# Gate and up projections of a SwiGLU layer by Strassen's seven products, down projection in one pass, on eight cores

## The edit

Two neighbouring blocks of gate (or of up) make a "quad": a weight matrix of 4096 x 256, cut into quarters of 2048 features x 128 columns (`w11, w21` in the first unit, `w12, w22` in the second). The hidden state is cut into quarters too (512 tokens x 2048 features). Instead of eight quarter products of 16 matmuls each (N = 512) there are seven, M1 to M7. Five of them take sums of weight quarters, computed anew for each quad in bfloat16: M1, M6 and M3 on VectorE, M7 and M4 on GpSimd. Five take sums of hidden-state quarters, computed once in `hsum_dve`. Afterwards ScalarE copies M5 and M2 out of PSUM, and VectorE makes the four results with eight sums of 128x512. Four blocks are left in the old way, 82 go by quads (82 steps, gate and up in turn). Gated blocks are written to memory (`ascr`); after the last quad all 86 are read back, and the down projection runs in one pass over 78 blocks, in chunks of up to six, then over the last eight as before. The partial sums that went to memory and back twice are left.

```diff
-GROUPS = [26, 26, 26, 8]
-G0 = [0, 26, 52, 78]
-CHUNKS = [7, 7, 6, 6]
-K0 = [0, 7, 14, 20]
+NREG = 4
+NQ = NFB - NREG
+JL = NFB - 8
+CHUNK0 = [(32, 6), (38, 6), (44, 6), (50, 6), (56, 6), (62, 6), (68, 4), (0, 6), (6, 6), (12, 6), (18, 6), (24, 6), (30, 2),
+          (72, 6)]
+CHUNK1 = CHUNK0[7:13] + CHUNK0[:7] + CHUNK0[13:]
+NCH = 14
...
+    def hsum(n):
+        return A(R2 + HS[n] * 16384, 8192, BF16).rearrange("p (k n) -> p k n", n=512)
+    HS = {"M5": 0, "M2": 1, "M1": 2, "M6": 3, "M7": 4}
+    WS = {"M1": 0 * 8192 + 4096, "M6": 1 * 8192 + 4096, "M3": 2 * 8192 + 4096, "M4": 3 * 8192 + 4096, "M7": 4 * 8192}
+    def wsum(n):
+        return A(R1 + WS[n], 2048, BF16)
...
+    def act_at(b):
+        return 2048 * b if b < 72 else MB + 2048 * (b - 72)
+    def act_blk(b):
+        return A(act_at(b), 1024, BF16)
+    W2 = [A(147456 + 6144 * i, 3072, BF16) for i in range(4)]
...
-        for j in range(3):
-            f1_dve(e, j, j, 1, 2 * j + 1)
+        hsum_dve(e, "M5")
+        f1_dve(e, 0, 0, 1, 1)
+        for b in range(8):
+            e.wait_ge(x1_out[b].sem, 16 * 4)
+        hsum_dve(e, "M2")
+        f1_dve(e, 1, 1, 1, 3)
+        hsum_dve(e, "M1")
+        f1_dve(e, 2, 2, 1, 5)
+        hsum_dve(e, "M6")
+        f1_dve(e, 3, 3, 0, 7)
+        e.wait_ge(f1_pe.sem, f1_pe["used", ("fu", 1)])
+        hsum_dve(e, "M7")
+        f1_dve(e, 3, 3, 1, 1)
+    def hsum_dve(e, n):
+        t0, k0, t1, k1, op = {"M1": (0, 0, 4, 16, ALU.add), "M2": (4, 0, 4, 16, ALU.add), "M5": (0, 0, 0, 16, ALU.add),
+                              "M6": (4, 0, 0, 0, ALU.subtract), "M7": (0, 16, 4, 16, ALU.subtract)}[n]
+        if n == "M5":
+            e.wait_ge(x_d.sem, x_d["xn", 7, 3])
+            e.wait_ge(h2_a.sem, h2_a[7, 3])
+        for t in range(4):
+            e.tensor_tensor(out=hsum(n)[:, :, t * 128:(t + 1) * 128], in0=HT1[:, t0 + t, k0:k0 + 16, :],
+                            in1=HT1[:, t1 + t, k1:k1 + 16, :], op=op).then_inc(hs_d.sem, hs_d.mark(n))
...
+    ORDER = ("M5", "M2", "M1", "M6", "M3", "M7", "M4")
+    HOLDS = {"M6": "22", "M3": "12", "M7": "11", "M4": "21"}
+    def bank_of(q, n):
+        return (7 * q + ORDER.index(n) + 2) % 8
...
+    def bank_free(e, q, n):
+        if n in ("M5", "M2"):
+            e.wait_ge(q_a.sem, q_a["copy" + n, q])
+        elif n == "M1":
+            e.wait_ge(q_d.sem, q_d["g1", q])
+        elif q % 2 == 0:
+            e.wait_ge(q_a.sem, q_a["silu" + HOLDS[n], q])
+        else:
+            e.wait_ge(q_d.sem, q_d["act" + HOLDS[n], q])
...
+    def quad_units(q):
+        p, u = divmod(q, 2)
+        kind = ("fg", "fu")[u]
+        return (kind, NREG + 2 * p), (kind, NREG + 2 * p + 1)
+    def h_part(row, col):
+        return HT1[:, 4 * row:4 * row + 4, 16 * col:16 * col + 16, :]
+    def product_raw(e, bank, key, col, n):
+        ins = None
+        for k in range(16):
+            ins = e.matmul(PS[bank][:, :], lhsT=u32(key)[:, 16 * col + k, :], rhs=hsum(n)[:, k, :], start=(k == 0),
+                           stop=(k == 15))
+        return ins
+    def product_sum(e, bank, n):
+        w = wsum(n).rearrange("p (k n) -> p k n", n=128)
+        ins = None
+        for k in range(16):
+            ins = e.matmul(PS[bank][:, :], lhsT=w[:, k, :], rhs=hsum(n)[:, k, :], start=(k == 0), stop=(k == 15))
+        return ins
+    def product_part(e, bank, n, row, col):
+        w = wsum(n).rearrange("p (k n) -> p k n", n=128)
+        h = h_part(row, col)
+        ins = None
+        for k in range(16):
+            ins = e.matmul(ps4(bank), lhsT=w[:, k, :], rhs=h[:, :, k, :], start=(k == 0), stop=(k == 15))
+        return ins
+    def quad_pe(e, q):
+        j0, j1 = quad_units(q)
+        for i, n in enumerate(ORDER):
+            b = bank_of(q, n)
+            if 7 * q + i >= 8:
+                bank_free(e, *((q - 1, ORDER[i - 1]) if i else (q - 2, "M4")))
+            elif i % 2 == 0:
+                e.wait_ge(f1_d.sem, f1_d[(1, 2, 3, 3)[i // 2], (1, 1, 0, 1)[i // 2]])
+            if n == "M5":
+                e.wait_ge(*unit_ready(j1))
+            elif n == "M2":
+                e.wait_ge(*unit_ready(j0))
+            elif n in ("M7", "M4"):
+                e.wait_ge(ws_p.sem, ws_p[n, q])
+            else:
+                e.wait_ge(ws_d.sem, ws_d[n, q])
+            if q == 0 and n in HS:
+                e.wait_ge(hs_d.sem, hs_d[n])
+            if n == "M5":
+                product_raw(e, b, j1, 1, "M5").then_inc(q_pe.sem, q_pe.mark((n, q)))
+            elif n == "M2":
+                product_raw(e, b, j0, 0, "M2").then_inc(q_pe.sem, q_pe.mark((n, q)))
+            elif n == "M3":
+                product_part(e, b, n, 0, 0).then_inc(q_pe.sem, q_pe.mark((n, q)))
+            elif n == "M4":
+                product_part(e, b, n, 1, 1).then_inc(q_pe.sem, q_pe.mark((n, q)))
+            else:
+                product_sum(e, b, n).then_inc(q_pe.sem, q_pe.mark((n, q)))
...
+    def quad_act(e, q):
+        e.wait_ge(q_pe.sem, q_pe["M5", q])
+        if q > 0:
+            e.wait_ge(q_d.sem, q_d["c12", q - 1])
+        e.activation(out=TS5, in_=psum_of(q, "M5"), func=AF.Copy).then_inc(q_a.sem, q_a.mark(("copyM5", q)))
+        e.wait_ge(q_pe.sem, q_pe["M2", q])
+        if q > 0:
+            e.wait_ge(q_d.sem, q_d["c21", q - 1])
+        e.activation(out=TS2, in_=psum_of(q, "M2"), func=AF.Copy).then_inc(q_a.sem, q_a.mark(("copyM2", q)))
+        if q % 2 == 0:
+            if q >= 2:
+                e.wait_ge(q_d.sem, q_d["act21", q - 1])
+            e.wait_ge(q_d.sem, q_d["c22", q])
+            e.activation(out=SG[3], in_=psum_of(q, "M6"), func=AF.Silu).then_inc(q_a.sem, q_a.mark(("silu22", q)))
+            e.wait_ge(q_d.sem, q_d["c12", q])
+            e.activation(out=SG[1], in_=psum_of(q, "M3"), func=AF.Silu).then_inc(q_a.sem, q_a.mark(("silu12", q)))
+            e.wait_ge(q_d.sem, q_d["c11", q])
+            e.activation(out=SG[0], in_=psum_of(q, "M7"), func=AF.Silu).then_inc(q_a.sem, q_a.mark(("silu11", q)))
+            e.wait_ge(q_d.sem, q_d["c21", q])
+            e.activation(out=SG[2], in_=psum_of(q, "M4"), func=AF.Silu).then_inc(q_a.sem, q_a.mark(("silu21", q)))
+    def wsum_dve(e, q, n):
+        j0, j1 = quad_units(q)
+        a, b = ring(j0), ring(j1)
+        w11, w21, w12, w22 = a[:, 0:2048], a[:, 2048:4096], b[:, 0:2048], b[:, 2048:4096]
+        if n == "M1":
+            e.wait_ge(*unit_ready(j0))
+            e.wait_ge(*unit_ready(j1))
+        if q > 0:
+            e.wait_ge(q_pe.sem, q_pe[n, q - 1])
+        x, y, op = {"M1": (w11, w22, ALU.add), "M6": (w11, w12, ALU.add), "M3": (w12, w22, ALU.subtract),
+                    "M4": (w21, w11, ALU.subtract), "M7": (w21, w22, ALU.add)}[n]
+        e.tensor_tensor(out=wsum(n), in0=x, in1=y, op=op).then_inc(ws_d.sem, ws_d.mark((n, q)))
+    def wsum_pool(e, q, n):
+        j0, j1 = quad_units(q)
+        a, b = ring(j0), ring(j1)
+        w11, w21, w12, w22 = a[:, 0:2048], a[:, 2048:4096], b[:, 0:2048], b[:, 2048:4096]
+        if n == "M7":
+            e.wait_ge(*unit_ready(j0))
+            e.wait_ge(*unit_ready(j1))
+        if q > 0:
+            e.wait_ge(q_pe.sem, q_pe[n, q - 1])
+        x, y, op = {"M1": (w11, w22, ALU.add), "M6": (w11, w12, ALU.add), "M3": (w12, w22, ALU.subtract),
+                    "M4": (w21, w11, ALU.subtract), "M7": (w21, w22, ALU.add)}[n]
+        e.tensor_tensor(out=wsum(n), in0=x, in1=y, op=op).then_inc(ws_p.sem, ws_p.mark((n, q)))
...
+    def gate_dve(e, q, n, bank):
+        p = q // 2
+        blk, half, sg = {"11": (0, 0, 0), "12": (1, 0, 1), "21": (0, 1, 2), "22": (1, 1, 3)}[n]
+        e.wait_ge(q_a.sem, q_a["silu" + n, q - 1])
+        e.wait_ge(q_d.sem, q_d["c" + n, q])
+        e.tensor_tensor(out=ACT[2 * (p % 2) + blk][:, half * 512:(half + 1) * 512], in0=SG[sg], in1=bank,
+                        op=ALU.mult).then_inc(q_d.sem, q_d.mark(("act" + n, q)))
+    def quad_dve(e, q):
+        u = q % 2
+        p = q // 2
+        more = q + 1 < NQ
+        e.wait_ge(q_a.sem, q_a["copyM2", q])
+        e.wait_ge(q_pe.sem, q_pe["M1", q])
+        e.tensor_tensor(out=TD, in0=psum_of(q, "M1"), in1=TS5, op=ALU.subtract).then_inc(q_d.sem, q_d.mark(("d1", q)))
+        e.tensor_tensor(out=TG, in0=psum_of(q, "M1"), in1=TS2, op=ALU.subtract).then_inc(q_d.sem, q_d.mark(("g1", q)))
+        if more:
+            wsum_dve(e, q + 1, "M1")
+        e.wait_ge(q_pe.sem, q_pe["M6", q])
+        e.wait_ge(q_d.sem, q_d["g1", q])
+        e.tensor_tensor(out=TG, in0=psum_of(q, "M6"), in1=TG, op=ALU.add).then_inc(q_d.sem, q_d.mark(("g2", q)))
+        if more:
+            wsum_dve(e, q + 1, "M6")
+        e.wait_ge(q_pe.sem, q_pe["M3", q])
+        e.wait_ge(q_d.sem, q_d["g2", q])
+        e.tensor_tensor(out=psum_of(q, "M6"), in0=psum_of(q, "M3"), in1=TG, op=ALU.add).then_inc(
+            q_d.sem, q_d.mark(("c22", q)))
+        e.wait_ge(q_d.sem, q_d["c22", q])
+        e.tensor_tensor(out=psum_of(q, "M3"), in0=psum_of(q, "M3"), in1=TS5, op=ALU.add).then_inc(
```

(178 more changed lines are left out.)

212 lines of the change are left out of this document (81 added, 131 removed).

## The computation

```python
D_MODEL, D_FF, BATCH, SEQ = 4096, 11008, 4, 2048
def reference(x, ...):
        # ---- token-mixing sub-layer (parallel head groups) ----
        h = rmsnorm(x, pre_mix_g[l])
        proj = jnp.einsum('bsd,de->bse', h, w_in[l])               # (B, S, D_IN)
        u, v, gate, xr = jnp.split(proj, [D_A, 2 * D_A, 2 * D_A + D_B], axis=-1)
        y_a = gmlp_mixer(u, v, gmlp_v_norm_g[l], w_spatial[l], b_spatial[l])
        y_b = rglru_mixer(gate, xr, w_conv[l], b_conv[l], w_r[l], b_r[l],
                          w_i[l], b_i[l], lru_lambda[l])
        y = jnp.concatenate([rmsnorm(y_a, out_norm_a_g[l]),
                             rmsnorm(y_b, out_norm_b_g[l])], axis=-1)  # (B, S, D_MIX)
        y = jnp.einsum('bse,ed->bsd', y, w_out[l])
        x = x + rmsnorm(y, post_mix_g[l])
        # ---- channel-mixing sub-layer: SwiGLU ----
        h = rmsnorm(x, pre_ffn_g[l])
        gu = jnp.einsum('bsd,df->bsf', h, w_ffn_in[l])
        g, up = jnp.split(gu, 2, axis=-1)
        f = jnp.einsum('bsf,fd->bsd', jax.nn.silu(g) * up, w_ffn_out[l])
        x = x + rmsnorm(f, post_ffn_g[l])
```

## Baseline

| what | value |
| --- | --- |
| median of 3 runs | 5591.53 us |
| profiled execution | 5602.5 us, span 5601.0 us |
| PE busy | 5292.8 us (94%) |
| DVE, ACT, POOL busy | 1169.5, 1203.5, 288.5 us |
| chain that ended last | PE 86%, DMA 6%, DVE 3%, ACT 3%, issue 2% |
| matmuls of gate and up (L398, with earlier projections) | x15104, 3303.2 us |
| matmuls of the down projection (L1481) | x5504, 1191.2 us |

### Its profile

How to read it: one execution, slowest core, us unless ns; L and a number is a source line. 1 busy time by engine, 2 the same in 40 slices (tenths; PEclk the granted TensorE clock), 3 DMA queues, 4 the chain that set the end, 5 groups by cost and what they waited for, 6 DMA issues and landing times.

```text
span 5601.0 us, 62051 instructions; the slowest of 8 cores (5578.2 to 5601.0 us)
## 1 busy us (share of the span) xinstructions
PE 5292.8 (94%) x24992; PEld 2415.7 (43%) x24992; DVE 1169.5 (21%) x1785; ACT 1203.5 (21%) x1856; POOL 288.5 (5%) x444
## 2 busy tenths in 40 slices
PE   3899889999899589999999999999999999999997
PEld 1344344444344244444444444444444444444443
DVE  3443346655212420000000000001100000011006
ACT  3554357777322320000011000000000000000003
POOL 0000000000000000000000000000000000000006
PEclk8888999999999789999999999999999999999999
DMA  6676433323755864444466444436774444377859
GB/s 169 139 153 136 79 71 62 61 52 69 169 119 119 260 162 76 76 76 76 87 132 130 94 75 75 77 73 135 176 165 76 76 77 78 68 167 172 150 122 318
DMA packets 178031, 650.74 MB, mean 116 GB/s; under 512 B 48978, under 2 KB 49362, under 8 KB 134866
## 3 DMA queue, kind: packets, MB, share of 16 engines
q0 software_dynamic: 54144, 372.27, 38.9%
q1 hardware_dynamic: 123604, 274.51, 15.2%
HBM read 903.87 MB, written 115.08 MB: 182 GB/s over the span
## 4 chain that ended last, share of the span: by engine, by line
PE 86%; DMA 6%; DVE 3%; ACT 3%; issue 2%; SPq 0%; DVEq 0%; POOL 0%; ACTq 0%; POOLq 0%
PE ps L398 56%; PE ps L1481 20%; PE ps L1066 7%; PE ps L447 2%; DMA SB<-x_own 2%; DMA hscr<-SB 1%; DMA yscr<-SB 1%; DMA out<-SB 1%; DVE SB L607 1%; ACT SB L510 0%; DMA SB<-out 0%; PE ps L392 0%; DVE SB L1600 0%; DVE SB L1354 0%; PE ps L885 0%
## 5 line engine op out<-in xcount | busy, mean ns | idle before, releaser
L398 PE MATMUL ps<-SB 128*128 128x512 bf16 x15104 | 3303.2, 381 | 25.7 <-DMA SB<-hscr 20.8
L398 PEld LDWEIGHTS ps<-SB 128*128 128x128 bf16 x15104 | 1480.1, 98 | 1812.9 <-issue 85.0
L1481 PE MATMUL ps<-SB 128*128 128x512 bf16 x5504 | 1191.2, 379 | 13.3 <-DVE SB L1589 12.3
L1481 PEld LDWEIGHTS ps<-SB 128*128 128x128 bf16 x5504 | 538.4, 98 | 665.6 <-issue 18.7
L1236 ACT ACTIVATE SB<-ps 128x512 f32<-128x512 f32 x172 | 102.7, 597 | 2927.3 <-PE ps L398 2927.3
L1361 DVE TENSOR_TENSOR SB<-SB,ps 128x512 bf16<-128x512 f32 x172 | 118.3, 688 | 2588.4 <-PE ps L398 2579.4
L1066 PE MATMUL ps<-SB 128*128 128x512 bf16 x2048 | 448.1, 382 | 0.1
L447 PE MATMUL ps<-SB 128*128 128x512 bf16 x1024 | 256.2, 415 | 60.2 <-DVE SB L623 53.7
L1066 PEld LDWEIGHTS ps<-SB 128*128 128x128 bf16 x2048 | 201.6, 99 | 244.5 <-issue 7.0
L1582 DVE TENSOR_TENSOR SB<-ps,SB 128x512 f32<-128x512 f32 x128 | 88.5, 692 | 629.9 <-PE ps L1481 629.9
L392 PE MATMUL ps<-SB 128*128 128x128 bf16 x768 | 70.2, 250 | 153.8 <-DVE SB L1354 84.1
(11 more groups left out here) (117 smaller groups left out, 1883.1 us busy)
## 6 DMA issues: line engine op xcount, KB each, us to landing
SB<-w_fi POOLq DMA_DIRECT2D x172, 1024.0 KB, 7.9
SB<-w_fm POOLq DMA_DIRECT2D x48, 1024.0 KB, 14.7
fscr<-SB SPq DMA_DIRECT2D x192, 256.0 KB, 7.6
SB<-w_fo POOLq DMA_DIRECT2D x48, 896.0 KB, 9.8
SB<-w_fo POOLq DMA_DIRECT2D x48, 768.0 KB, 6.4
SB<-w_o POOLq DMA_DIRECT2D x32, 1024.0 KB, 10.4
out<-SB SPq DMA_DIRECT2D x64, 512.0 KB, 10.0
SB<-fscr SPq DMA_DIRECT2D x128, 256.0 KB, 12.4
```

What stands on the lines that cost most here:

```text
L398: ins = e.matmul(ps4(bank), lhsT=u32(key)[:, kc, :], rhs=ht[:, 4 * half:4 * half + 4, kc, :], start=(kc == 0), stop=(kc == KC - 1))
L1481: ins = e.matmul(PS[bank][:, :], lhsT=act_blk(k0 + k)[:, tg * 128:(tg + 1) * 128], rhs=u[:, k, :], start=(first and k == 0), stop=(last an ...
```

## On the chip

Run time went down by 4.4%.

| | before | after |
| --- | --- | --- |
| median | 5588.61 us | 5341.01 us |
| profiled execution, span of the slowest core | 5601.0 us | 5337.7 us |
| ratio after / before | | 0.9559, 95% interval 0.9538 to 0.9581 |

The change saves 248 us, 4.4%.

A forecast was written before the change was run, and what follows sets the result against it. The prediction took TensorE as the bound where the change acts: 5591.5 us, less 283 us of matmuls, plus 12 us for the start of the products and the return of gated blocks, gives 5320 us, range 5295 to 5385.

The forecast's parts named there:

- The bound and the saving: Gate and up projections: TensorE is the bound at about 216 ns a matmul; 82 x 16 fewer matmuls remove 283 us.
- The added work hides: In each 24.2 us step VectorE takes 14 to 16 us, GpSimd about 12.6, ScalarE under 4; neither holds TensorE back.
- The way to the other side: In the steps GpSimd, sharing with long VectorE sums, takes 14.5 us a sum; kernel ends about 5800 us; slower: 0.05.
- The start of the products: Before first product: 20 hidden-state sums, 46 us, beside ten half blocks, 69 us; with gated-block return 5 to 25 us.
- The return of the gated blocks: Before the down projection: bringing gated blocks back from memory, priced with the start of the products at 5 to 25 us.
- The step that failed: Last stage of the kernel: stays as it is, with 40 us of idle TensorE, nothing added for it.

## Afterwards

### Why the time fell by 248 us and not by 283

The forecast was 5320 us (5295 to 5385), from 283 us saved and 12 us paid; measured were 5341 us, from 283 us saved and 37 us paid.

The cause of the gain: TensorE sets the length of every step of the gate and up projections, and a step has 112 matmuls where it had 128. Steps are 24.17 us long against 27.6, and 82 of them give 283 us. With the missing product made again and all else of the change kept, the kernel took 1.0069 of the time of before, and from the first untouched block to the end 283.4 us more than with seven products: the whole gain is the product left out, and everything else of the change costs about 38 us (3602.9 us against 3565.2 us before).

- The bound and the saving. The prediction took TensorE as the bound at 216 ns for a matmul and 82 x 16 of them as saved, 283 us on the path. That held to a microsecond (283.4 us).
- The added work hides. The prediction expected VectorE at 14 to 16 us and GpSimd at 12.6 us of a step of 24.2 us. The conclusion held, with no wait of TensorE for a sum in any step; the sizes were too large. VectorE works 41% of the time, 10 us of a step, because a weight sum took 1.25 us in the mean and not 2.28 to 3, and GpSimd 39%, 9.4 us of a step, with 4.13 us for a sum and not 5.7. The 2.28 us came from a row whose operands were float32; these are bfloat16. The Trainium skill, on the page "VectorE: DVE Perf Modes", section "The perf-mode tier table (the rule you actually need)", has 1224 ns for `tensor_tensor` on 2,048 bfloat16 elements in SBUF and 2293 ns on float32: the traces agree with both, 1215 ns in the median and 2283 ns. With all five sums on VectorE the time was the same, 0.9559 of that of before, so that GpSimd has two of them makes no difference either. One size was too small: beside a sum of GpSimd a weight sum of VectorE was priced at 3 us, and where the two met, at the start of the products, it took 5.08 us. In the steps they hardly meet, which the prediction did not argue. Had all three met one, VectorE would have had some 22 of the 24.2 us to work (an estimate: 8 x 0.69 + 1.4 + 3 x 5.08), so that the margin came out as wide as it did is luck.
- The way to the other side, in which GpSimd is slowed by long sums of VectorE to 14.5 us for a sum, did not come: its longest sum took 5.03 us, against 4.06 us in the median. Where the two met they took turns, so that a sum of GpSimd waited for one sum of VectorE and not for several.
- The start of the products. It cost nothing: no wait of TensorE lies between the half blocks and the first product. The 20 sums of hidden states took 1.22 us each, 24 us, and not 46.
- The return of the gated blocks. Priced at 5 to 25 us together with the start, it cost 13 us (11 to 13 on the eight cores), all of it the return. The code lets the loads go as soon as each piece of room is free, up to 20 us before the last product ends, but SyncE issues them in order behind a store that needs that product. With the last two stores put behind the first seven loads the stretch from the first untouched block to the end fell by 12.5 us and at most 3.4 us of wait were left.
- The step that failed: that the last stage (the last eight hidden blocks, with the final normalisation) stays as it is, with 40 us of idle TensorE. It grew from 152.0 to 175.6 us, and this was priced at nothing. Before, eight blocks of projections, 222 us, lay between the down projection and this stage, and its weights were issued during them, the last of them 69 us ahead of the stage; the change removes that interval. Now GpSimd issues the eight loads, in order, only behind the last load of the down projection, which waits for a ring buffer until some 37 us before the stage starts. There they meet the loads of partial sums, residual and gain at a DMA share of 0.99, and land after 52 us in the median. They were slow before too, 40 us in the median; what is gone is the head start. TensorE waits 23 us for them, at a granted clock of 0.68 in that window. Issued between the other loads, with the same bytes, they make the last stage 31 us shorter and the down projection ahead of it 11 us longer, 20 us less in all.

So the sum was 5591.5 - 283 + 12 by the prediction and is 5588.6 - 283 + 13 + 24 = 5343 us, of which 5341 us were measured. With both orders of issue changed the ratio to the kernel before fell from 0.9559 to 0.9499.

### What to carry to other kernels

Here one engine was busy without a gap, and arithmetic that took work off it was worth that work to a microsecond, because each added piece fitted its own interval of the step; price each engine per step and look at the slack between "may start" and "is wanted". Then look at the seams that the change makes: the moments at which buffers change hands. GpSimd and SyncE issued their loads in order here, so a load whose room had long been free went no earlier than whatever stood before it; read the last wait ahead of it, not its own. Issue what a later stage needs so far ahead that it lands under load in time. And price a sum from a row with the same element types.

### What the runs showed of the hardware

Sums of VectorE and of GpSimd with both operands in SBUF went one after the other, not side by side, when they met. At the start of the products, three sums of VectorE (2087.15 to 2098.36 us) stand beside two of GpSimd:

```profile
2087.53 9.76 POOL L1650 TENSOR_TENSOR SB<-SB 128x2048 bf16<-128x2048 bf16 x2
```

VectorE needs 11.21 us for three that take 3.6 alone, GpSimd 9.76 us for two that take 8.08. All five alone would take 11.7 us. One by one, the three of VectorE and the first of GpSimd are:

```profile
2087.15 1.22 DVE L1636 TENSOR_TENSOR SB<-SB 128x2048 bf16<-128x2048 bf16 x1
2088.29 5.08 DVE L1636 TENSOR_TENSOR SB<-SB 128x2048 bf16<-128x2048 bf16 x1
2093.29 5.07 DVE L1636 TENSOR_TENSOR SB<-SB 128x2048 bf16<-128x2048 bf16 x1
```

```profile
2087.53 4.76 POOL L1650 TENSOR_TENSOR SB<-SB 128x2048 bf16<-128x2048 bf16 x1
```

The first sum of VectorE is not held up; GpSimd's first, begun beside it, takes 4.76 us and not 4.06; VectorE's second ends at 2093.37 us, 1.1 us after GpSimd's first; and so on in turns. On each of the eight cores these three sums take 11.21 or 11.22 us. The Trainium skill says on the page "GPSIMD Engine Reference", section "8. Key points", that GpSimd shares its SBUF interfaces with VectorE and meets instructions with two SBUF inputs there; these lines agree. In these lines each engine waits for one instruction of the other, and since GpSimd's are longer, VectorE's grow more. In the steps the weight sums hardly meet, minimum and median of VectorE's are 1207 and 1215 ns:

```profile
L1636 DVE TENSOR_TENSOR SB<-SB x246: 1207/1215/5079, 2087.2 to 4039.2; 128x2048 bf16<-128x2048 bf16 x123
```

A sum of VectorE with one operand in PSUM was not held up: beside GpSimd's two sums from 2324.87 to 2333.20 us it took 0.70 us, which is also the mean of all 82.

```profile
2328.35 0.70 DVE L1694 TENSOR_TENSOR ps<-ps,SB 128x512 f32<-128x512 f32 x1 [2.49 <-PE ps L1571]
```

The meeting at the start cost the kernel nothing, but by little: TensorE wanted the third sum of VectorE at 2100.09 us, and it ended at 2098.36 us.

The other number is the time to landing of a load of 1 MB. It was 9.4 us in the median of the gate and up loads of the changed kernel. The eight loads of the last stage took 52.1 us when issued within 6.5 us beside other loads, 40.2 us before the change when issued over 150 us among the last loads of the projections, and 18.8 us when issued over 45 us between the loads of the down projection. The DMA engines were as good as full in all three (shares of 0.99, 0.93 and 1.01), so the share alone did not tell how late a load landed.
